# One-hot matrices of three token tiles spread over four routing selections

### Which function is being tuned?

```python
s1 = jnp.einsum('nhd,kd->nhk', q[:, :, 0], k_sub1)        # 8 heads, 128 keys on either side
s2 = jnp.einsum('nhd,kd->nhk', q[:, :, 1], k_sub2)
v1, i1 = lax.top_k(s1, 16)
v2, i2 = lax.top_k(s2, 16)
cand = (v1[..., :, None] + v2[..., None, :]).reshape(N, 8, 256)
sc, pos = lax.top_k(cand, 16)
idx = take_along_axis(i1 * 128 + i2, pos)                 # 16 experts per head and token
wts = softmax(sc)
...
act = gelu(einsum('nhed,nd->nhe', u_exp[idx], x))
out = einsum('nhe,nhed->nd', wts * act, v_exp[idx])
```

### What was edited?

Both tables get a pattern of twelve groups, which four times over makes the 48; one selection now has twelve groups beside it (TURN) instead of sixteen, and selection 4 has twelve too. In all 48 groups `one1` is made 28 times by ScalarE, 12 times by VectorE and 8 times by GpSimd (before: 24, 12 and 12), `one2` 32 times by VectorE and 16 times by GpSimd (before: 36 and 12). VectorE's `one2`, before eight tensor_scalar operations with two steps each (equal, then times the weight; 128 elements to a partition), is now two tensor_tensor operations over all eight tokens (1024 elements to a partition): one that compares and one that multiplies in place. The groups' places in a selection are counted anew (two and one at a time in the top-16 search).

```diff
-    FIRST_BY = 4 * ("act", "dve", "act", "pool")
-    SECOND_BY = 4 * ("dve", "pool", "dve", "dve")
+    TURN = ND * NQ // (TT - 1)
+    FIRST_BY = ("act", "dve", "act", "pool", "act", "dve", "act", "act", "act", "dve", "act", "pool")
+    SECOND_BY = ("dve", "pool", "dve", "dve", "dve", "pool", "dve", "pool", "dve", "pool", "dve", "dve")
...
+        def second_equal(dve, Q):
+
+            if Q >= RING2:
+                dve.wait_ge(w_ready, 2 * (Q - RING2) + 2)
+            t, q = divmod(Q, NQ)
+            dve.tensor_tensor(one2[:, Q % RING2], iota.unsqueeze(1).broadcast_to([P, 8, P]),
+                              id_t[:, t % 2, 1, 8 * q:8 * q + 8].unsqueeze(2).broadcast_to([P, 8, P]),
+                              ALU.is_equal).then_inc(s_equal, 1)
+
+        def second_weigh(dve, Q):
+
+            t, q = divmod(Q, NQ)
+            dve.wait_ge(s_equal, makers(SECOND_BY, Q)[1])
+            dve.tensor_tensor(one2[:, Q % RING2], one2[:, Q % RING2],
+                              id_t[:, t % 2, 2, 8 * q:8 * q + 8].unsqueeze(2).broadcast_to([P, 8, P]),
+                              ALU.mult).then_inc(s_one2["dve"], 1)
...
-            for t in range(ND):
-                turn_ids(t)
-                for q in range(NQ):
-                    spread(t, q)
+            for Q in range(ND * NQ):
+                if Q % TURN == 0 and Q // TURN < ND:
+                    turn_ids(Q // TURN)
+                spread(*divmod(Q, NQ))
...
+                    by_dve = makers(SECOND_BY, Q)[0] == "dve"
+                    if by_dve:
+                        second_equal(dve, Q)
                     if makers(FIRST_BY, Q)[0] == "dve":
                         first_hot(dve, "dve", Q)
-                    if makers(SECOND_BY, Q)[0] == "dve":
-                        second_hot(dve, "dve", Q)
-
-            def settle():
-                extra(2)
+                    if by_dve:
+                        second_weigh(dve, Q)
+
+            def settle(count=1):
+                extra(count)
...
-                    settle()
+                    settle(2 - r)
...
-                    settle()
+                    settle(1 + r)
...
-                        settle()
+                        settle(2)
...
-                equal = iter(range((t - 1) * NQ, t * NQ) if 0 < t <= ND else ())
+                equal = iter(range((t - 1) * TURN, t * TURN) if t > 0 else ())
...
-                extra(NQ)
+                extra(TURN)
```

More of the change, by code:

```diff
@@ L2106, in route @@
         s_ex, s_exd, gate, route_done = sem("r_ex"), sem("r_exd"), sem("r_gate"), sem("r_done")
-        id_ready, id_taken, s_dist = (sem("r_" + n) for n in ("idready", "idtaken", "dist"))
+        id_ready, id_taken, s_dist, s_equal = (sem("r_" + n) for n in ("idready", "idtaken", "dist", "equal"))
         s_one1 = {who: sem("r_one1" + who) for who in ("act", "pool", "dve")}
@@ L2224, in _ @@
             weights(0)
[L2225 to L2238, removed]
+            for Q in range(ND * NQ):
+                t, q = divmod(Q, NQ)
+                s = Q // TURN
+                if Q % TURN == 0 and s < ND:
+                    act.wait_ge(id_ready, s + 1)
+                    act.activation(id_t[:, s % 2].rearrange("p a n -> p (a n)"), ps[:, 5, 0:3 * P],
+                                   ACT.Copy).then_inc(id_taken, 1)
+                if q == 0:
+                    act.wait_ge(id_taken, t + 1)
+                near(t, q)
+                if Q > 0:
+                    take(*divmod(2 * Q - 2, NW))
+                    take(*divmod(2 * Q - 1, NW))
+                if Q % TURN == 9:
+                    weights(s + 1)
+            take(ND - 1, NW - 2)
+            take(ND - 1, NW - 1)
         @block.vector
```

### What does the profiler show before the change?

The page is one execution under the profiler, slowest core; times in us unless marked ns, Lnnn a source line. Parts: engine busy times, 40 slices in busy tenths (PEclk is TensorE's granted clock), DMA queues, the critical chain, the costliest instruction groups (busy, mean ns, idle before and its releaser), DMA issues. The chain is left out here.

```text
span 5174.7 us, 59886 instructions
## 1 busy us (share of the span) xinstructions
PE 4849.2 (94%) x23049; PEld 4014.8 (78%) x23049; DVE 3266.7 (63%) x4442; ACT 1471.1 (28%) x1965; POOL 1457.6 (28%) x1042
## 2 busy tenths in 40 slices
PE   6899999999998898998994589999999999999998
PEld 2577777778886656887783579999999899999997
DVE  2222111216765253233558979999999999999997
ACT  4331111222223121222324623233232323323333
POOL 0000000000000131000004835555555555555541
PEclk7999999999999999999996889999999999999999
DMA  9324434443333474323402699999999999999997
GB/s 385 145 93 152 172 144 162 155 149 112 103 111 110 168 265 151 124 82 125 147 32 52 141 343 399 394 396 398 401 397 398 402 400 395 396 395 396 397 391 268
DMA packets 417923, 1273.54 MB, mean 246 GB/s; under 512 B 129876, under 2 KB 154340, under 8 KB 335226
## 3 DMA queue, kind: packets, MB, share of 16 engines
q1 hardware_dynamic: 311972, 630.22, 33.8%
q0 software_dynamic: 96112, 618.32, 29.9%
q10 hardware_dynamic: 9616, 22.02, 1.3%
HBM read 1175.54 MB, written 96.00 MB: 246 GB/s over the span
## 5 line engine op out<-in xcount | busy, mean ns | idle before, releaser
L230 PE MATMUL ps<-w_hi,act_hi 128*128 128x512 f32 x3040 | 1207.8, 397 | 46.0 <-DVE w_lo L225 16.5
L231 PE MATMUL ps<-w_lo,act_hi 128*128 128x512 f32 x3040 | 1191.1, 392 | 0.0
L232 PE MATMUL ps<-w_hi,act_lo 128*128 128x512 f32 x3040 | 1189.9, 391 | 0.0
L225 DVE TENSOR_TENSOR w_lo<-w_stage,w_hi 128x2048 fp32r<-128x2048 f32 x152 | 347.9, 2289 | 749.9 <-ACT w_hi L221 748.9
L230 PEld LDWEIGHTS ps<-w_hi,act_hi 128*128 128x128 f32 x3040 | 575.2, 189 | 201.6 <-issue 54.9
L2534 PE MATMUL ps<-act_hi,x_hi 128*128 128x384 f32 x2048 | 692.5, 338 | 37.3 <-DVE x_lo_early L2689 29.2
L2506 POOL DMA_INDIRECT u_ring<-u_exp,idx_all x256 | 541.1, 2114 | 544.6 <-DVE u_ring L2706 469.4
L2535 PE MATMUL ps<-act_lo,x_hi 128*128 128x384 f32 x2048 | 690.1, 337 | 0.0
L2506 POOL DMA_INDIRECT v_ring<-v_exp,idx_all x256 | 527.2, 2060 | 508.7 <-DVE acc L2725 457.6
L232 PEld LDWEIGHTS ps<-w_hi,act_lo 128*128 128x128 f32 x3040 | 574.8, 189 | 122.2
L231 PEld LDWEIGHTS ps<-w_lo,act_hi 128*128 128x128 f32 x3040 | 575.6, 189 | 116.8 <-issue 1.5
(11 more groups left out here) (354 smaller groups left out, 6300.7 us busy)
## 6 DMA issues: line engine op xcount, KB each, us to landing
w_stage<-w_in SPq DMA_DIRECT2D x96, 1024.0 KB, 5.4
u_early<-u_turned SPq DMA_DIRECT2D x129, 512.0 KB, 8.8
u_early<-v_exp SPq DMA_DIRECT2D x128, 512.0 KB, 9.6
w_stage<-w_ada SPq DMA_DIRECT2D x48, 1024.0 KB, 8.4
ada_st<-w_ada SPq DMA_DIRECT2D x48, 1024.0 KB, 8.1
x_stage<-u_turned SPq DMA_DIRECT2D x85, 512.0 KB, 9.4
x_stage<-v_exp SPq DMA_DIRECT2D x85, 512.0 KB, 9.6
d_w<-w_buf SPq DMA_DIRECT2D x6, 4096.0 KB, 20.8
```

The costliest lines, as they stand in the source:

```text
L225: dve.tensor_tensor(w_lo[:, q % 2], w_in_st[:, q], w_hi[:, q % 2].bitcast(F32), ALU.subtract).then_inc(w_split, 1)
L230: pe.matmul(out, lhs[0], rhs[0], start=first, stop=False)
L231: pe.matmul(out, lhs[0], rhs[1], start=False, stop=False)
L232: return pe.matmul(out, lhs[1], rhs[0], start=False, stop=last)
```

### How fast was the old version?

| | before |
|---|---|
| median time | 5174.52 us |
| profiled execution, its own time | 5176.31 us |
| its span | 5174.7 us |
| VectorE busy, 2800 to 2950 us | 140.6 of 150 us |
| GpSimd busy, 2800 to 2950 us | 140.0 of 150 us |
| ScalarE busy, 2800 to 2950 us | 112.8 of 150 us |
| TensorE busy, 2800 to 2950 us | 95.4 of 150 us |
| first tile's ids turned by ScalarE, start | 2779.0 us |
| first SyncE load issue of the experts | 2990.23 us |

### What did the forecast say?

VectorE was taken to set the pace before, GpSimd nearly as full; after the change, GpSimd's 225 to 249 us from 2780, then the last store, landing 38 to 62 us behind the old end. Forecast 5216 us, range 5185 to 5240.

### What happened to the run time?

The kernel now needs 0.83% more time.

The changed kernel takes 5218.03 us (median of four runs, 5216.02 to 5220.56) against 5176.04 us (four runs of the kernel before): a ratio of the means of 1.0083, 95% interval 1.0067 to 1.0099.

A forecast was written before the change was run, and what follows sets the result against it.

The forecast's parts named there:

- Eight tokens at once is no cheaper for VectorE: VectorE's `one2` groups in routing: two tensor_tensor operations cost 2.42 us a group, against 2.3 us before.
- GpSimd is held up for 0.5 to 0.8 of the time of VectorE's tensor_tensor operations: Routing: about 77 us of new tensor_tensor beside GpSimd adds 38 to 62 us to its work.
- GpSimd's whole work: GpSimd's groups, 154 us, plus hindrance in four selections and by the new operations: 225 to 249 us from 2780 on.
- GpSimd then sets the end, holds VectorE by the rings, and the last store comes on top: Routing's end: GpSimd ends at 3005 to 3029, its rings hold VectorE back, the last store lands at 3028 to 3052.
- the sum: End of routing: the last store lands 38 to 62 us behind the old end.
- VectorE gains some 5 us: VectorE in routing: making four weighted groups fewer saves it some 5 us.
- 12 us of loss even without hindrance: Routing's end: last groups finish at about 2980, so the store lands near 3002, 12 us after the old end.
- The strongest way to the other side: Routing: GpSimd not hindered, last store hidden, VectorE's shorter work counts; about 5166 us; faster by over 0.2% had chance 0.06.

### Why was the prediction right, and where its terms were off?

The main cause of the slower kernel is that VectorE's new tensor_tensor operations, with both inputs in SBUF, hold up GpSimd: its busy time in the stage rises to 227.5 us, against 182.9 with the old operations put back. The prediction named the tensor_tensor operations, though not that it is their second SBUF input. It was shown twice: with only those operations put back to eight tensor_scalar operations the kernel took 5179.22 us instead of 5218.03, and with the same operations kept, but one of their two inputs moved from SBUF to PSUM, it took 5186.52 us. The new operations alone, made in the kernel before with nothing else changed, cost 47 us (5221.94 against 5174.66), no less than all parts together.

**Eight tokens at once is no cheaper for VectorE: right.** The forecast was 2.42 us for a group by two operations against 2.3 us by eight. Measured were 2.55 us beside GpSimd (81.5 us for 32 groups) and 2.43 us with an input in PSUM (77.7 us), against 2.32 us by eight tensor_scalar operations (74.1 us for the same 32 groups).

**GpSimd is held up for 0.5 to 0.8 of the time of VectorE's tensor_tensor operations: right, in the lower half.** The prediction took the share from two GpSimd groups of the kernel before, which took 7.34 and 11.12 us. VectorE's tensor_tensor operations in the time of the first (one line) and of the second (three lines) took 1.2 and 5.9 us, 4.7 us apart, for 3.8 us more on GpSimd, a share of 0.8:

```profile
2854.68 1.20 DVE L2118 TENSOR_TENSOR one<-kc,id_t 128x1024 f32<-128x1024 f32 x1
...
2885.04 2.27 DVE L2327 TENSOR_TENSOR hot<-pf,kc 128x2048 f32<-128x2048 f32 x1
2887.35 2.43 DVE L2329 TENSOR_TENSOR hot<-hot,topf 128x2048 f32<-128x2048 f32 x1
2889.70 1.21 DVE L2118 TENSOR_TENSOR one<-kc,id_t 128x1024 f32<-128x1024 f32 x1
```

Against the changed kernel with tensor_scalar put back, GpSimd's busy time rose from 182.9 to 227.5 us, 44.6 us for 81.5 us of the new operations, a share of 0.55. Against the changed kernel with ids in PSUM, where it is 175.6 us, the share is 0.64. Against the kernel before, the new form alone added 52.7 us for 91.6 us of such operations, 0.58. GpSimd's whole work was put at 225 to 249 us and is 227.5; the part of it that was there without the new operations was put at 186 us (24 groups at 7.34 and 4.63 us, and 8 us of hindrance in each of four selections) and is 182.9 with tensor_scalar put back. The mechanism is one that the Trainium skill states. Its page "SBUF — State Buffer", in the section on the two separate sides, says that VectorE and GpSimd share one pair of SBUF ports; of a VectorE operation with two SBUF inputs and a GpSimd operation that reads SBUF, the one that starts first holds the pair for the whole instruction, and the other one blocks. The trace agrees that the second SBUF input decides, 1368 against 969 ns for GpSimd's operation; GpSimd lost 0.55 to 0.64 of the time of VectorE's new operations, not all of it.

**GpSimd then sets the end, holds VectorE by the rings, and the last store comes on top: right.** GpSimd has no gap between its groups from 2775.7 to 3003.1 us, VectorE waits 18.4 us for buffers ahead of its `one1`, and the last store is issued at 3007.2 and followed by the experts' first load at 3028.9. Forecast were 3005 to 3029 for GpSimd's end, counted from a start at 2780, and 3028 to 3052 for the store's landing. The time, 5218.03 us, is 2 us from the forecast 5216, and so close a hit is in part luck: the sum, 38 to 62 us behind the old end, gives 5212 to 5236 us, and nothing in it says why the forecast stands low in that range.

**"VectorE gains some 5 us", and 12 us of loss even without hindrance, because the last store would then begin only near VectorE's end: mis-sized.** With the tensor_scalar form put back, VectorE ends its routing 18.5 us sooner than in the kernel before. Of that, 10.0 us is less busy time (226.5 to 216.5 us from the stage's start to VectorE's end), mainly the four `one2` groups fewer (82.7 to 74.1 us). The other 8.5 us is less waiting, 6.9 us of it the wait for turned ids, 7.1 us before and 0.2 after. The four selections remove that wait: alone, they brought VectorE's end 11.5 us forward, with the same fall from 7.1 to 0.2. The prediction had that wait in its rows and left it out of the sum. The miss did not reach the forecast time, since GpSimd and not VectorE set the end. So the exposed store costs little when nothing else is slow: 4.6 us over the kernel before with the tensor_scalar form, 11.8 us with the old tables too. It still takes back what VectorE gained, since the experts then begin 20.9 us after VectorE's last instruction where it had been 0.9 us.

**The strongest way to the other side, GpSimd not hindered, the last store hidden and a time of 5166 us: it did not come about.** With tensor_scalar put back, with ids in PSUM, and with the four selections alone, GpSimd's `one2` operation took 969 to 1066 ns, no more than about the 1053 before. The experts still began 20.9 to 21.8 us after VectorE's end, and none of the three kernels was faster than the kernel before (5179.22, 5186.52 and 5186.43 us).

### What carries over to other kernels?

Before work is merged into wide tensor_tensor operations on VectorE, look at what GpSimd does at the same time: the price is paid in GpSimd's durations, which show in the rows as a higher mean for the same operation, and an input in PSUM avoided it here. Fewer operations alone are no gain: eight two-step operations of 128 elements were cheaper here than two one-step operations of 1024. And when work is spread evenly up to the end of a stage, what must follow its last piece, here a store of 20.7 us, is no longer hidden: the stage ends with its last piece and what hangs on it, not with its busiest engine.

### What did the runs show of the hardware that was not expected?

An operand in PSUM cost VectorE nothing here: the compare over 1024 elements took 1207 ns in the mean with ids in PSUM and 1228 ns with ids in SBUF, the multiply 1221 and 1317 ns. With both inputs in SBUF GpSimd loses much (969 to 1368 ns for an operation). VectorE's multiply is 96 ns longer, but that this too comes from GpSimd was not tried apart.

GpSimd's loss is uneven: in the changed kernel one `one2` operation took 782 ns at best, 935 in the median and 3527 at most; with the ids in PSUM 775, 787 and 2746:

```profile
L2135 POOL TENSOR_SCALAR one<-kc,id_t x128: 782/935/3527, 2775.7 to 2997.6; 128x128 f32<-128x128 f32 x128
```

```profile
L2135 POOL TENSOR_SCALAR one<-kc,id_t x128: 775/787/2746, 2781.8 to 2955.5; 128x128 f32<-128x128 f32 x128
```

Read one by one from the trace, the long operations that are left with the ids in PSUM fit the same cause. Of the 128, 91 run at no moment beside a VectorE tensor_tensor operation with two SBUF inputs, and not one of them takes over 797 ns. All 14 that take over 1.6 us stand beside such an operation: `one1`, or one of 2048 elements in the selection, which the change left as it was. The longest, 2746 ns, shares 2.3 us with two of these.
